# Last MLP product in two passes with a running final norm, and RMS statistics summed on TensorE alone

### What is the reference?

```python
def rmsnorm(x, g):
    xf = x.astype(jnp.float32)
    y = xf * lax.rsqrt(jnp.mean(xf * xf, axis=-1, keepdims=True) + EPS)
    return (y * g.astype(jnp.float32)).astype(x.dtype)

def sq_relu_mlp(h, w1, w2):
    return jnp.square(jax.nn.relu(h @ w1)) @ w2
...
    for i in range(DEPTH):
        ...
        x = x + g1 * y
        h = modulate(rmsnorm(x, norm_mlp_g[i]), sh2, sc2)
        x = x + g2 * sq_relu_mlp(h, mlp_w1[i], mlp_w2[i])
        ...
    return rmsnorm(x, final_g)
```

### Which lines change?

Every `norm_stat` now takes 8 matmuls; the form with the reduction is gone. That concerns nine statistics: three tiles of 408, 404 and 404 tokens in layer 0, tiles of 384 and 512 ahead of the attention, two tiles of 512 ahead of the last MLP group, and two of 512 in the final norm. The last `mlp_2` is written out anew. Output chunks 0 to 3 are made for both tiles of 512 tokens. Chunks 4 to 7 are made first for the tile of 512 and for 256 tokens of the other, then, with the eight weight buffers kept in SBUF, for the last 256 tokens. Each chunk is squared and added to the statistics (three PSUM banks) as soon as it is complete. Blocks 0 and 1 are scaled and stored during the last pass; the outputs go through the queues of SyncE and ScalarE in turn, one chunk at a time, and GpSimd with ScalarE scale two chunks of the last block.

```diff
-    def norm_stat(sq, N, rs, red=False):
-
+    def norm_stat(sq, N, rs):
         bk = P.bank()
-        if red:
-
-            P.addc(TMP[0][:, 0:N], sq[:, :, 0:N])
-            P.copy(SQHI[:, 0:N], TMP[0][:, 0:N])
-            P.tt(SQLO[:, 0:N], TMP[0][:, 0:N], SQHI[:, 0:N], ALU.subtract)
-            P.mm(bk[:, 0:N], ONESM, SQHI[:, 0:N], start=True, stop=False)
-            P.mm(bk[:, 0:N], ONESM, SQLO[:, 0:N], start=False, stop=True)
-        else:
-            for c in range(NCH):
-                P.mm(bk[:, 0:N], ONESM, sq[:, c, 0:N], start=(c == 0), stop=(c == NCH - 1))
+        for c in range(NCH):
+            P.mm(bk[:, 0:N], ONESM, sq[:, c, 0:N], start=(c == 0), stop=(c == NCH - 1))
         rms_of(bk, N, rs)
...
-    run_all(mlp_2(l1[1]))
-    for t in (2, 3):
-        for f in fin_pieces(t):
-            f()
+    P.ring, P.rr = list(range(5)), 0
+    SQL = [P.t("sql", E0 + i * 1024, [512], BF16) for i in range(4)]
+    blocks = [(0, 0, 512, P.bk(7)[:, 0:512], RS[0][:, 0:512]), (1, 0, 256, P.bk(6)[:, 0:256], RS[1][:, 0:256]),
+              (1, 256, 512, P.bk(5)[:, 0:256], RS[1][:, 256:512])]
...
+    for j in range(12, 16):
+        w2_of[j] = HB[(j - 12) // 2][:, (j % 2) * 2048:(j % 2) * 2048 + 2048]
+        P.dma("pool", w2_of[j], d_w2[1, j // 2, j % 2], slot="w2l%d" % j)
...
+    def last_res(bk, ti, a, b, fo):
+        xv = tiles[2 + ti][0][0][:, fo, a:b]
+        P.stt(xv, bk[:, 0:b - a], MOD[:, 1, 40 + fo, 0:1], xv, ALU.mult, ALU.add)
+        sq = rot("sql", SQL)
+        P.act(sq[:, 0:b - a], xv, AF.Square)
+        for t_, a_, b_, sb, _ in blocks:
+            if t_ == ti and a <= a_ and b_ <= b:
+                P.mm(sb, ONESM, sq[:, a_ - a:b_ - a], start=(fo == 0), stop=(fo == NCH - 1))
+
+    def last_fin(k, c):
+        ti, a, b, sb, rs = blocks[k]
+        xv = tiles[2 + ti][0][0][:, c, a:b]
+        if k == 2 and c in (2, 5):
+            tmp = TMP[c % 2][:, 0:b - a]
+            P.tt(tmp, xv, rs, ALU.mult, eng="pool")
+            P.act(xv, tmp, AF.Copy, scale=GVEC[:, 4, c:c + 1])
+        else:
+            P.stt(xv, xv, GVEC[:, 4, c:c + 1], rs, ALU.mult, ALU.mult)
+        t0 = (2 + ti) * 512
+        outs.append(P.dma("sp" if c % 2 == 0 else "act", d_out[:, c, t0 + a:t0 + b], xv))
+
+    for fo in range(4):
+        bks = [P.bank(), P.bank()]
+        for j in (2 * fo, 2 * fo + 1):
+            w2_of[j] = w_take(("w2", 1, 1, j))
+            for ti in range(2):
+                last_mm(bks[ti], ti, 0, 512, j)
+            ST.free()
+        for ti in range(2):
+            last_res(bks[ti], ti, 0, 512, fo)
+    for fo in range(4, NCH):
...
+        for ti, a, b, _, _ in blocks[0:2]:
+            bk = P.bank()
+            for j in (2 * fo, 2 * fo + 1):
+                last_mm(bk, ti, a, b, j)
+            last_res(bk, ti, a, b, fo)
+    for k in range(2):
+        rms_of(blocks[k][3], blocks[k][2] - blocks[k][1], blocks[k][4])
+    for fo in range(4, NCH):
+        bk = P.bank()
+        for j in (2 * fo, 2 * fo + 1):
+            last_mm(bk, 1, 256, 512, j)
+        last_res(bk, 1, 256, 512, fo)
+        for c in (2 * fo - 8, 2 * fo - 7):
+            last_fin(0, c)
+        for c in (2 * fo - 8, 2 * fo - 7):
+            last_fin(1, c)
+    rms_of(blocks[2][3], 256, blocks[2][4])
+    for c in range(NCH):
+        last_fin(2, c)
```

More of the change, by code:

```diff
@@ L548, in build @@
     EDGE = const("edge", [8, 8], F32)
-    SQHI = const("sqhi", [512], BF16)
     XM = P.t("xm", 6144, [NCH, NM], F32)
@@ L570, in build @@
     TMP = [ft("tmp", 110336 + i * 2048, [512], F32) for i in range(2)]
-    SQLO = ft("sqlo", 110336 + 2048, [512], BF16)
     MBS = [P.bk(7), P.bk(6)]
@@ L641, in plan_mlp @@
         for j in range(16):
-            ST.add(("w2", l, g, j), d_w2[l, j // 2, j % 2])
+            if (l, g) != (1, 1) or j < 12:
+                ST.add(("w2", l, g, j), d_w2[l, j // 2, j % 2])
             if j in q0:
@@ L706, in norm_apply, with norm_pieces @@
             o += N
-    def norm_pieces(tile, h, rs, l, n, eng="act", parts=1, tmps=None, red=False):
+    def norm_pieces(tile, h, rs, l, n, eng="act", parts=1, tmps=None):
         N = width(tile)
-        return [(lambda i=i: norm_sq(tile, h, i, parts)) for i in range(parts)] + [lambda: norm_stat(h, N, rs, red)] + \
+        return [(lambda i=i: norm_sq(tile, h, i, parts)) for i in range(parts)] + [lambda: norm_stat(h, N, rs)] + \
                [(lambda c=c: norm_apply(tile, rs, l, n, h, c, eng, tmps)) for c in range(NCH)]
@@ L1044, in l0_state, with st_norm @@
         return st
-    def st_norm(st, ti, eng="act", parts=2, red=False):
-        return norm_pieces(st["pieces"][ti], st["H2"][ti], st["rs"][ti], st["l"], 1, eng, parts, st.get("tmp"), red)
+    def st_norm(st, ti, eng="act", parts=2):
+        return norm_pieces(st["pieces"][ti], st["H2"][ti], st["rs"][ti], st["l"], 1, eng, parts, st.get("tmp"))
     ga = l0_state(0, [tiles[4], cols(0, 416), cols(416, 416)])
@@ L1058, in build @@
     run_all(mlp_1(ga))
-    nB = sum([st_norm(gb, i, red=True) for i in range(3)], [])
+    nB = sum([st_norm(gb, i) for i in range(3)], [])
     spread(mlp_2(ga), nB, 0)
@@ L1085, in wo_c, with l1_norm @@
         return WO0 if c == 0 else WO17[:, c - 1, :]
-    def l1_norm(t, rs, eng="act", parts=2, red=False):
-        return norm_pieces(tiles[t], HH[t], rs, 1, 0, eng, parts, red=red)
+    def l1_norm(t, rs, eng="act", parts=2):
+        return norm_pieces(tiles[t], HH[t], rs, 1, 0, eng, parts)
     wq, rope_slots, rope_of = [], [], {}
@@ L1230, in wo_mm @@
             yield 4 * 512 * MMN
-    n4, n0 = l1_norm(4, RS[0], red=True), l1_norm(0, RS[1], red=True)
+    n4, n0 = l1_norm(4, RS[0]), l1_norm(0, RS[1])
     def early_dma():
@@ L1390, in fin_pieces @@
         return [(lambda i=i: norm_sq(tiles[t], sqv(SQF, 512), i, 4)) for i in range(4)] + \
-               [lambda: norm_stat(sqv(SQF, 512), 512, rs, t < 2)] + [(lambda c=c: fin(c)) for c in range(NCH)]
+               [lambda: norm_stat(sqv(SQF, 512), 512, rs)] + [(lambda c=c: fin(c)) for c in range(NCH)]
     run_all(mlp_a)
-    spread(mlp_2(l1[0]), st_norm(l1[1], 0, red=True) + st_norm(l1[1], 1, red=True))
+    spread(mlp_2(l1[0]), st_norm(l1[1], 0) + st_norm(l1[1], 1))
     spread(mlp_1(l1[1]), fin_pieces(0) + fin_pieces(1), 2, 2)
-    run_all(mlp_2(l1[1]))
@@ L1397, in build @@
-    for t in (2, 3):
-        for f in fin_pieces(t):
-            f()
+    P.ring, P.rr = list(range(5)), 0
+    SQL = [P.t("sql", E0 + i * 1024, [512], BF16) for i in range(4)]
+    blocks = [(0, 0, 512, P.bk(7)[:, 0:512], RS[0][:, 0:512]), (1, 0, 256, P.bk(6)[:, 0:256], RS[1][:, 0:256]),
+              (1, 256, 512, P.bk(5)[:, 0:256], RS[1][:, 256:512])]
+    last = l1[1]
+    w2_of = {}
+    for j in range(12, 16):
+        w2_of[j] = HB[(j - 12) // 2][:, (j % 2) * 2048:(j % 2) * 2048 + 2048]
+        P.dma("pool", w2_of[j], d_w2[1, j // 2, j % 2], slot="w2l%d" % j)
@@ new lines, in last_mm @@
+    def last_mm(bk, ti, a, b, j):
+        w = w2_of[j].rearrange("p (a b) -> p a b", a=16)
+        for h in range(16):
+            P.mm(bk[:, 0:b - a], w[:, h, :], last["HID"](ti, 16 * (j % 2) + h)[:, a:b],
+                 start=(j % 2 == 0 and h == 0), stop=(j % 2 == 1 and h == 15))
+    def last_res(bk, ti, a, b, fo):
[6 more added lines that the diff above has]
+                P.mm(sb, ONESM, sq[:, a_ - a:b_ - a], start=(fo == 0), stop=(fo == NCH - 1))
@@ new lines, in build @@
+    for fo in range(4):
[9 more added lines that the diff above has]
+        for j in (2 * fo, 2 * fo + 1):
+            if j < 12:
+                w2_of[j] = w_take(("w2", 1, 1, j))
+        for ti, a, b, _, _ in blocks[0:2]:
[3 more added lines that the diff above has]
+            last_res(bk, ti, a, b, fo)
```

### What did one profiled run look like?

The page is one execution under the profiler, slowest core; times in us unless marked ns, Lnnn a source line. Parts: engine busy times, 40 slices in busy tenths (PEclk is TensorE's granted clock), DMA queues, the critical chain, the costliest instruction groups (busy, mean ns, idle before and its releaser), DMA issues.

```text
span 1517.9 us, 23136 instructions; the slowest of 8 cores (1510.5 to 1517.9 us)
## 1 busy us (share of the span) xinstructions
PE 1419.9 (94%) x8297; PEld 689.0 (45%) x8382; DVE 667.9 (44%) x1030; ACT 581.2 (38%) x841; POOL 303.8 (20%) x371
## 2 busy tenths in 40 slices
PE   1699999999999999999988999899999999999996
PEld 0344445555555555555543334334444444444442
DVE  0177874446421444514249657443445412663013
ACT  2464363335110333413027778773335202432001
POOL 2025400010110000010136666551000000000000
PEclk9999999999999999999998999999999999999998
DMA  9664815545663455573363000401454454655533
GB/s 190 154 125 74 135 29 93 89 87 97 123 104 63 79 103 94 102 120 56 62 102 61 8 2 1 70 1 22 77 76 75 72 79 74 125 101 94 78 61 111
DMA packets 39808, 124.15 MB, mean 82 GB/s; under 512 B 4240, under 2 KB 4624, under 8 KB 39312
## 3 DMA queue, kind: packets, MB, share of 16 engines
q0 software_dynamic: 29504, 102.90, 41.7%
q1 hardware_dynamic: 10192, 19.76, 4.2%
HBM read 217.15 MB, written 8.39 MB: 149 GB/s over the span
## 4 chain that ended last, share of the span: by engine, by line
PE 85%; DVE 6%; DMA 3%; issue 2%; ACT 2%; POOL 1%; SPq 0%; DVEq 0%; ACTq 0%; POOLq 0%
PE ps L387 85%; DVE tmp_65 L429 3%; DMA xm_56<-xT 2%; DMA ring_59<-ada_r 1%; ACT rs_64 L397 0%; DVE xm_56 L424 0%; SPq L452 0%; DVE tmp_66 L414 0%; ACT xb_70 L397 0%; POOL qt_124 L414 0%; DVE tb_129 L414 0%; DVE tb_131 L414 0%; DVE sqlo_67 L414 0%; DVE tmp_65 L414 0%; DVE tb_132 L433 0%
## 5 line engine op out<-in xcount | busy, mean ns | idle before, releaser
L424 DVE SCALAR_TENSOR_TENSOR xm_56<-ps,mod_44,xm_56 128x512 f32<-128x512 f32 (+2 forms) x136 | 97.2, 718 | 277.8 <-PE ps L387 277.4
L397 ACT ACTIVATE tmp_65<-ps 128x512 f32<-128x512 f32 (+2 forms) x156 | 84.6, 542 | 219.5 <-PE ps L387 157.5
L397 ACT ACTIVATE tmp_66<-ps 128x512 f32<-128x512 f32 (+2 forms) x157 | 85.1, 542 | 154.6 <-PE ps L387 90.2
L397 ACT ACTIVATE sqf_178<-xm_56 128x1024 bf16<-128x1024 f32 x16 | 16.7, 1052 | 169.6 <-DVE xm_56 L424 159.5
L387 PE MATMUL ps<-xb_70,win_69 128*128 128x512 bf16 (+1 forms) x190 | 49.7, 420 | 10.3 <-ACT xb_70 L397 9.5
L387 PE MATMUL ps<-h_0_100,ring_62 128*128 128x408 bf16 (+3 forms) x336 | 58.9, 334 | 0.0
L387 PE MATMUL ps<-h_0_100,ring_59 128*128 128x384 bf16 (+3 forms) x336 | 58.9, 335 | 0.0
L387 PE MATMUL ps<-hid_101,ring_62 128*128 128x416 bf16 (+3 forms) x288 | 51.0, 335 | 0.0
L387 PE MATMUL ps<-h_0_100,ring_61 128*128 128x416 bf16 (+3 forms) x288 | 50.5, 335 | 0.0
L387 PE MATMUL ps<-h_0_100,ring_60 128*128 128x416 bf16 (+3 forms) x288 | 50.4, 335 | 0.0
L387 PE MATMUL ps<-h_0_100,ring_58 128*128 128x416 bf16 (+3 forms) x288 | 50.4, 335 | 0.0
(11 more groups left out here) (812 smaller groups left out, 3175.7 us busy)
## 6 DMA issues: line engine op xcount, KB each, us to landing
ring_62<-w_r POOLq DMA_DIRECT2D x27, 512.0 KB, 6.3
ring_60<-w_r POOLq DMA_DIRECT2D x27, 512.0 KB, 5.9
ring_59<-w_r POOLq DMA_DIRECT2D x26, 512.0 KB, 6.1
ring_58<-w_r POOLq DMA_DIRECT2D x24, 512.0 KB, 7.1
ring_61<-w_r POOLq DMA_DIRECT2D x24, 512.0 KB, 6.2
outT<-xm_56 SPq DMA_DIRECT2D x16, 512.0 KB, 3.7
xm_56<-xT SPq DMA_DIRECT2D x6, 1024.0 KB, 9.4
ring_59<-ada_r POOLq DMA_DIRECT2D x12, 512.0 KB, 5.8
```

Source lines behind the costliest of these rows:

```text
L397: return self.S.op("act", lambda e: e.activation(out, in_, func, bias=bias, scale=scale), reads=[in_, scale, bias], writes=[out], cost=175 ...
L424: return self.S.op("dve", lambda e: e.scalar_tensor_tensor(out, in0, scalar, in1, op0, op1), reads=[in0, in1, scalar], writes=[out], cost= ...
```

### What were the times without the change?

| what | value |
|---|---|
| metric, median | 1519.5 us |
| the profiled execution | 1519.5 us |
| its span, slowest core | 1517.9 us (cores 1510.5 to 1517.9) |
| TensorE (PE) busy | 1419.9 us, 94%, 8297 matmuls |
| VectorE (DVE) busy | 667.9 us, 44% |
| ScalarE (ACT) busy | 581.2 us, 38% |
| GpSimd (POOL) busy | 303.8 us, 20% |
| granted TensorE clock, this core | 0.985 |
| chain that ended last | PE 85%, DVE 6%, DMA 3%, issue 2%, ACT 2% |

### Did it help?

Run time stayed within half a per cent, down by 0.46%.

The kernel after took 1513.45 us (median of 4 runs, 1510.93 to 1514.01), the kernel before 1519.63 us in 4 runs beside it. The ratio is 0.9954, 95% interval 0.9936 to 0.9971: faster by 6.2 us (4.4 to 9.7), 0.46%. The profiled execution has a span of 1512.1 us on its slowest core (cores 1502.9 to 1512.1), where it was 1517.9 us.

What follows compares the result with a forecast made beforehand. TensorE was taken to bound the kernel where the change acts. From 1519.5 us, 6.6 saved at the end net of statistics passes, 1 added for splitting and 0.3 off for statistics elsewhere gave 1513.6 us, range 1509 to 1518.

Steps and rivals of the forecast that it cites:

- The end: Behind the last MLP matmul: 8.4 us would follow where 18.2 us had, as most of the final norm runs under matmuls.
- Stores of a quarter of the size: At the kernel's end: the last store, of a quarter of the bytes, would take about 2.4 us against 3.7.
- Ln and Exp: In the final norm of the last 256 tokens: 0.5 us each, from 0.63 for 512 tokens.
- the step from the last scaling to the end of the program: Behind the six last scalings: only a store of a quarter of the bytes, about 2.4 us.
- The price in the last product: In the last MLP product: 3.2 us for 15 statistics passes on TensorE, and 1 us for splitting matmuls.
- splitting matmuls of 512 tokens into two of 256: In the last MLP product: 128 more matmuls, which may cost 1 us.
- The statistics elsewhere: The nine former reductions: added TensorE passes and removed waits nearly cancel, net -0.3 us.
- 49 further matmul passes: On TensorE, for the 4160 tokens of the nine reductions: 0.215 us a pass, 10.5 us added.
- TensorE's waits for the split sums: At the nine former reductions: waits of 6.4 and 4.9 us go away; waits for squares may take back 0.5 us.
- The strongest way to a slower time: Statistics matmuls wait in 20 places and weight loads hold 256-token matmuls; 12 us would end at 1525; chance of slower 0.08.

### Why the prediction came true in its total, and where it was wrong

The forecast was 1513.6 us, the measured time 1513.45 us. That they agree so closely is luck: the total hides two errors of opposite sign, of 5.9 and 3.1 us.

The gain has two parts. The larger is that TensorE no longer stops for the sums that VectorE had reduced and split: the stages up to the last product take 6.2 us less. The smaller is the final norm that runs under the last product: the end is 6.0 us shorter and the last product 3.6 us longer, 2.5 us in all. Each part was made alone, and the stages that it concerns then took what they take in the whole change. With the statistics changed alone the kernel took 0.9976 of its time before (0.9966 to 0.9986), with the last product and its running norm changed alone 0.9978 (0.9965 to 0.9990); their product is the 0.9954 of the whole change. The stages sum to 8.7 us and the whole time fell by 6.2 us (4.4 to 9.7). The difference lies in start-up and attention and is not explained.

**The end, forecast to give 9.8 us, gave 6.0 us.** The forecast put 8.4 us behind the last MLP matmul, where 18.2 us had been. It was 12.4 us. Stores of a quarter of the size did land sooner (2.1 us on SyncE's queue, 2.7 us on ScalarE's, against 3.7 us of those before), Ln and Exp took 0.47 and 0.42 us, as estimated. What was mis-sized is the step from the last scaling to the end of the program: 2.4 us, as if the last store were the end, where 5.9 us passed. About 2 us of it is GpSimd: its drain, 9.1 us from the start of its two products, ends 2 us after SyncE had seen all stores. A smaller part is that the first two scalings, beside GpSimd, took 1044 and 942 ns and not 480, so that six took 3.5 us and not 2.9. With the two chunks given back to VectorE, what follows the last residual fell from 12.0 to 9.0 us, which is 3.0 us of the 4.0 us missed: 2.0 us because the end then comes 0.2 us after SyncE has seen the stores and not 2.2 us, and 1.0 us because SyncE sees them 8.8 and not 9.8 us after the last residual. "The shared pair is an exclusive lock, not a bandwidth split", says the Trainium skill (SBUF — State Buffer, SBUF: two separate sides), for a VectorE operation with two SBUF inputs beside a GpSimd operation that reads SBUF. Both are such operations, and the trace agrees in that only the scalings that overlap GpSimd's products were long. Whether it is a lock or a share the trace does not show: the first scaling started 0.05 us before GpSimd's product and was still the long one, and it ended 0.27 us after that product.

**The price in the last product, forecast at 4.2 us, was 3.6 us.** The forecast was 3.2 us for 15 passes of statistics and 1 us for splitting matmuls of 512 tokens into two of 256; the product took 103.72 us and not 100.15. Matmuls of 256 tokens started every 0.109 us, half of the 0.215 us of 512, so the 256 of them cost (0.109 - 0.1077) x 256 = about 0.3 us and not 1.

**The statistics elsewhere, forecast to cancel, gave 6.2 us.** This is the second error. The forecast set 49 further matmul passes, 10.5 us, against TensorE's waits for the split sums, 6.4 and 4.9 us. The passes were priced rightly: in each of the last two stages before the last product, two tiles need 12 passes more, and these stages took 103.60 and 124.32 us, against 101.00 and 121.73 us in a kernel that kept the reductions without the waits. That is 2.6 us for 12 passes, 0.216 us each. The error is in the waits, which the forecast took at their length. The first product of the last group had two stops of 2.9 us in it (2.57 and 0.32 us the first, 2.54 and 0.42 us the second). With the same work and without the stops it took 121.73 us and not 131.35, so each stop cost 4.8 us. Of the 1.9 us beyond the stop's length, 1.3 us is the clock: behind the stop TensorE's granted clock was 0.53 for 3 us, and eight matmuls took 3.07 us in place of 1.89, and on the one core where the second stop was not followed by a lower clock the stage was 1.3 us shorter. The other 0.6 us was not taken apart. After the change these stretches run at 1.00:

```profile
1290.00:1300.00 10.00, 10.00 (x48) 4.54 (x47) 7.78 (x12) 6.43 (x9) 1.06 (x2) 1.00 0.71 170
```

That it is the stop, and not the reduction, was shown with the reductions kept and only the scheduler's price for one corrected, from 4.4 to the measured 7.2 us. TensorE's two matmuls then stood later in its order, its waits for them fell from 11.3 us to 0.7 us, the six stages up to the last product took 14.6 us less, and the whole kernel 0.9922 of the time before (0.9898 to 0.9946). So at least the gain of the whole change (ratio 0.9954, 0.9936 to 0.9971) was to be had with one number and the old statistics, which need 49 passes (10.5 us) fewer on TensorE. The two stops of 2.5 us follow from that number: a reduction of 7.2 us that is planned at 4.4 leaves TensorE 2.8 us early, and the waits were 2.57 and 2.54 us. Not every reduction held TensorE up: on the slowest core, three of the nine had their matmuls late enough in its order to cost no wait.

The strongest way to a slower time, squares that hold up TensorE in each chunk and weight loads that hold up matmuls of 256 tokens, did not come: the one wait for a square of the running norm was 1.1 us, behind the last product, and the matmuls of 256 tokens started every 0.109 us.

Open: in the 1.0 us by which the stores were done sooner without GpSimd, the slowed scalings, the two scalings more on VectorE and ScalarE's copies were not separated by a run. Start-up varies by 5 to 8 us and attention by 1 to 5 us between cores of one kernel, so a difference of 1 us in them could not be seen.

### What carries over to other kernels?

A wait of TensorE can cost more than its length, as the clock behind it may be lower: 4.8 us here for a stop of 2.9 us, while behind stops of 1.3 us and less (0.92 and 0.42 us, 0.43 and 0.25 us) the clock stayed at 1.00. Before a slow operation of another engine is taken out because TensorE waits for it, compare its measured time with what the scheduler believes, and move TensorE's use of it later: here that alone took 11.9 us off (8.2 to 15.5), and replacing it 3.6 us (2.1 to 5.2). At the end of a program every engine's drain counts: here two products of under 1 us on GpSimd, 9.3 us before the end, set the end. When the time of a stage is taken from one engine's instructions, make sure that those did not wait for something of their own engine.

### What was not expected of the hardware?

- GpSimd's drain at the program's end took about 9 us in every kernel here: 9.10 us on every core from the start of two products of 0.72 and 0.90 us, 8.8 to 9.9 us in the kernel before and 9.1 to 10.2 us without the products, both from the issue of a weight transfer. It stood in the way only where the two products came last.
- VectorE's scaling of 128x256 took 1044 and 942 ns beside GpSimd's products and 472 to 483 ns alone.
- A stop of TensorE of 2.5 us was followed by 3 us at a granted clock of 0.53, but not always: of the 16 such stops on the eight cores one, of 2.54 us like its neighbours, left the clock at 1.00, and the stage took 130.0 us on that core and 131.3 to 131.5 us on the seven others.
- Splitting a matmul of 512 tokens into two of 256 was nearly free: starts every 0.109 us against 0.215 us.
